# A two-layer hybrid decoder trunk on one core: both gate panels ahead of the branch panels, and the merged sum turned by halves

## The diff under test

In closing ssd and mla both gate panels now come before the branch panels: gate 0, y turned over, gate 1, branch 0, branch 1 (sgu keeps its order). The panel list, and so the loads, are reordered to match. The merged sum is turned over by halves: the first half inside `br_mla1`, after its second piece, the second half between `out0`'s first two pieces and `out1`'s. The out-projection runs by halves of K: pieces 0 and 1 of `out0`, then 0 and 1 of `out1`, then 2 and 3 of `out0`, then 2 and 3 of `out1`. The turned sum goes to `hT_hi`/`hT_lo`, not to `yT_hi`/`yT_lo`. PE waits for the turned tiles by their banks' semaphores (`given`), and the small copy at L1835 that signalled them falls away. `release` of `out0`'s slot now stands between the last piece of `out0` and piece 2 of `out1`.

```diff
-        for n in range(2):
-            out += [(f"gate_{br}{n}", "in", C_GATE + D * b + N * n, N), (f"br_{br}{n}", br, N * n, N)]
+        gates = [(f"gate_{br}{n}", "in", C_GATE + D * b + N * n, N) for n in range(2)]
+        sums = [(f"br_{br}{n}", br, N * n, N) for n in range(2)]
+        out += [gates[0], sums[0], gates[1], sums[1]] if br == "sgu" else gates + sums
...
-    j += closing("mla")
-    j += [f"mT{t}{h}" for h in range(2) for t in range(NT)]
+    j += [x for i in BOTH_GATES_FIRST[:4] for x in closing_part("mla", i)]
+    j += ["mT00", "mT10"] + closing_part("mla", 4) + ["mT01", "mT11"]
...
+BOTH_GATES_FIRST = (0, 1, 3, 2, 4)
...
+EARLY_PIECES = {"mT00": (("br_mla1", 0), ("br_mla1", 1)), "br_mla10": (("br_mla1", 2), ("br_mla1", 3)),
+                "mT01": (("out0", 0), ("out0", 1)), "out00": (("out1", 0), ("out1", 1), ("out0", 2), ("out0", 3)),
+                "out10": (("out1", 2), ("out1", 3))}
...
-                for i in range(5):
-                    close_part("mla", i, o, lambda t: passed(pe, "o_made", (4, 12)[t]))
-                for hh in range(2):
-                    passed(pe, "gated", 10 + 2 * hh)
-                    for t in range(NT):
-                        turn_over(f"mT{t}{hh}", [merged[:, t, c * P:(c + 1) * P] for c in range(4 * hh, 4 * hh + 4)])
-                passed(pe, "yT_lo_made", 16)
-                project("out0", ysplit)
-                project("out1", ysplit)
-                release()
+                for i in BOTH_GATES_FIRST:
+                    close_part("mla", i, o, lambda t: passed(pe, "o_made", (4, 12)[t]),
+                               (lambda r: turn_merged(0) if r == 1 else None) if i == 4 else None)
+                merged_split(0)
+                out0 = project("out0", hsplit, 2)
+                turn_merged(1)
+                out1 = project("out1", hsplit, 2)
+                merged_split(1)
+                out0(2, 4)
+                release()
+                out1(2, 4)
                 release()
...
                 turned("yT_mla", yT_hi, yT_lo, halves("yT_mla"))
                 merge("mla", 0)
+                turned("mT", hT_hi, hT_lo, halves("mT")[:2])
                 merge("mla", 1)
-                turned("mT")
+                turned("mT", hT_hi, hT_lo, halves("mT")[2:])
```

More of the change, by code:

```diff
@@ L110, in closing_part @@
     return [f"{what}_{br}{n}{t}" for t in range(NT)]
+BOTH_GATES_FIRST = (0, 1, 3, 2, 4)
 def closing(br):
[L114 removed]
+    return [x for i in BOTH_GATES_FIRST for x in closing_part(br, i)]
 GROUPS = [(0, 4 * q, 4) for q in range(4)] + [(1, 2 * q, 2) for q in range(8)]
@@ L155 @@
 WHOLE = ("uq", "ukv")
[L156 to L163, removed]
-    for job in JOBS:
[L165 to L183, removed]
@@ L186, with piece_order @@
-NEEDED, USED = pieces_needed()
+EARLY_PIECES = {"mT00": (("br_mla1", 0), ("br_mla1", 1)), "br_mla10": (("br_mla1", 2), ("br_mla1", 3)),
+                "mT01": (("out0", 0), ("out0", 1)), "out00": (("out1", 0), ("out1", 1), ("out0", 2), ("out0", 3)),
+                "out10": (("out1", 2), ("out1", 3))}
+def piece_order():
+    order, before_job = [], {}
+    use_of = {p[0]: use for use, p in enumerate(PANELS)}
+    for job in JOBS:
+        name, last = job[:-1], job[-1]
+        if job.startswith("xbc"):
+            n = int(last)
+            now = [(f"xbc{n // 2}", 2 * (n % 2)), (f"xbc{n // 2}", 2 * (n % 2) + 1)]
+        elif job in EARLY_PIECES:
+            now = EARLY_PIECES[job]
+        elif last == "0" and name in use_of and name not in WHOLE:
+            now = [(name, r) for r in range(4)]
+        else:
+            now = []
+        order += [(use_of[p], r) for p, r in now]
+        before_job[job] = len(order)
+    return order, before_job
@@ new lines, with pieces_used @@
+MIXER_PIECES, NEEDED = piece_order()
+assert len(MIXER_PIECES) == len(set(MIXER_PIECES)) == 4 * (len(PANELS) - len(WHOLE))
+def pieces_used():
+    used, counted = {}, 0
+    for c, (use, r) in enumerate(MIXER_PIECES):
+        name = PANELS[use][0]
+        ends = name.startswith("xbc") and r % 2 or r == 3
+        counted += not ends
+        if not ends:
+            used[c] = ("piece", counted)
+        elif name.startswith("xbc"):
+            used[c] = ("job", f"xbc{2 * int(name[3:]) + r // 2}")
+        else:
+            used[c] = ("job", name + "1")
+    return used
@@ L879, in split_piece, with project @@
                     return mixer_piece(c)[2:]
-                def project(name, lhs):
+                def project(name, lhs, upto=4, between=None):
                     s, _, width = panel(name)
                     banks = [bank(f"{name}{t}") for t in range(NT)]
-                    for r in range(4):
-                        hi, lo = split_piece()
-                        for t in range(NT):
[L888 to L899, removed]
-                            release()
-                    unreleased.append((s, bank_full, L * len(JOBS) + turn[0]))
@@ L904, in close_part @@
+                    quarters(0, upto)
+                    return quarters
+                def close_part(br, i, y, ready, between=None):
                     if i == 1:
```

78 lines of the change are left out of this document (55 added, 23 removed).

## What the kernel has to compute

```python
h = RMSNorm(x);  P = h @ W_in
x = x + W_out( sum_i sigmoid(G_i) * (branch_i(P_i) @ W_br_i) )    # i = ssd, sgu, mla
x = x + FFN(RMSNorm(x))     # dense SwiGLU in layer 0, top-2-of-8 SwiGLU experts in layer 1
```

## Baseline

| | us |
|---|---|
| median of 3 runs | 2078.32 |
| lowest and highest of them | 2078.29, 2082.77 |
| the profiled execution | 2086.88 |
| its span | 2085.1 |
| PE busy in it | 1973.6 (95%) |
| DVE, ACT busy | 1527.7 (73%), 1260.8 (60%) |

### Profiler output for the unedited kernel

The page is one execution under the profiler, slowest core; times in us unless marked ns, Lnnn a source line. Parts: engine busy times, 40 slices in busy tenths (PEclk is TensorE's granted clock), DMA queues, the critical chain, the costliest instruction groups (busy, mean ns, idle before and its releaser), DMA issues.

```text
span 2085.1 us, 24081 instructions
## 1 busy us (share of the span) xinstructions
PE 1973.6 (95%) x9456; PEld 1634.9 (78%) x9456; DVE 1527.7 (73%) x1906; ACT 1260.8 (60%) x1588; POOL 1.2 (0%) x9
## 2 busy tenths in 40 slices
PE   6898999979998898999979999999999999999998
PEld 6687877768887687877768888888888888888787
DVE  6667564554438567564559889898988989989897
ACT  5665463344335665463347777677767767777675
POOL 0000000000000000000000000000000000000000
PEclk9999997999998999997979999999999999999999
DMA  7344432435535344332389999899999999999891
GB/s 229 127 138 145 138 121 81 161 121 184 179 126 185 124 130 151 130 122 81 121 308 374 344 353 376 324 375 347 350 358 341 375 331 367 349 353 375 308 376 71
DMA packets 220037, 497.84 MB, mean 239 GB/s; under 512 B 8630, under 2 KB 14996, under 8 KB 219668
## 3 DMA queue, kind: packets, MB, share of 16 engines
q1 hardware_dynamic: 219924, 496.29, 66.4%
HBM read 495.22 MB, written 1.05 MB: 238 GB/s over the span
## 4 chain that ended last, share of the span: by engine, by line
PE 88%; DVE 6%; ACT 4%; issue 2%; DMA 0%; POOLq 0%; SPq 0%; DVEq 0%; PEldq 0%; ACTq 0%
PE ps L836 12%; PE ps L838 12%; PE ps L837 12%; PE ps L892 7%; PE ps L893 6%; PE ps L894 6%; PE ps L827 6%; PE ps L829 6%; PE ps L828 6%; PE ps L1133 2%; PE ps L807 1%; PE ps L783 1%; PE ps L1145 1%; PE ps L936 1%; PE ps L935 1%
## 5 line engine op out<-in xcount | busy, mean ns | idle before, releaser
L1530 DVE TENSOR_TENSOR w_lo<-piece,w_hi 128x1024 fp32r<-128x1024 f32 (+1 forms) x742 | 854.7, 1212 | 93.9 <-ACT w_hi L1194 93.8
L1194 ACT ACTIVATE w_hi<-piece 128x1024 fp32r<-128x1024 f32 (+1 forms) x742 | 731.5, 1047 | 81.5 <-PE ps L829 37.9
L836 PE MATMUL ps<-w_hi,xg_hi 128*128 128x512 f32 x896 | 354.9, 396 | 4.9 <-DVE xg_lo L2023 3.1
L1588 DVE TENSOR_TENSOR w_lo<-piece,mixer_hi 128x1024 fp32r<-128x1024 f32 (+1 forms) x192 | 229.1, 1215 | 168.7 <-ACT mixer_hi L1243 168.5
L838 PE MATMUL ps<-w_hi,xg_lo 128*128 128x512 f32 x896 | 350.1, 391 | 0.0
L837 PE MATMUL ps<-w_lo,xg_hi 128*128 128x512 f32 x896 | 349.7, 390 | 0.0
L1243 ACT ACTIVATE mixer_hi<-piece 128x1024 fp32r<-128x1024 f32 (+1 forms) x192 | 197.6, 1049 | 203.9 <-PE ps L894 167.6
L827 PE MATMUL ps<-w_hi,hid_hi 128*128 128x512 f32 x536 | 209.4, 391 | 1.5 <-DVE hid_lo L1564 1.5
L829 PE MATMUL ps<-w_hi,hid_lo 128*128 128x512 f32 x536 | 208.8, 390 | 0.0
L828 PE MATMUL ps<-w_lo,hid_hi 128*128 128x512 f32 x536 | 208.6, 389 | 0.0
L836 PEld LDWEIGHTS ps<-w_hi,xg_hi 128*128 128x128 f32 x896 | 168.9, 189 | 39.1 <-DVE xg_lo L2023 3.3
(11 more groups left out here) (270 smaller groups left out, 2598.5 us busy)
## 6 DMA issues: line engine op xcount, KB each, us to landing
piece<-in_moe_w_gate SPq DMA_DIRECT2D x56, 2048.0 KB, 8.1
piece<-in_moe_w_up SPq DMA_DIRECT2D x56, 2048.0 KB, 8.3
piece<-in_moe_w_down SPq DMA_DIRECT2D x56, 2048.0 KB, 8.5
piece<-in_w_in SPq DMA_DIRECT2D x30, 2048.0 KB, 9.1
piece<-in_ffn_w_gate SPq DMA_DIRECT2D x5, 2048.0 KB, 7.8
piece<-in_ffn_w_up SPq DMA_DIRECT2D x5, 2048.0 KB, 7.9
piece<-in_ffn_w_down SPq DMA_DIRECT2D x5, 2048.0 KB, 8.2
piece<-in_w_br_ssd SPq DMA_DIRECT2D x4, 2048.0 KB, 8.5
```

The source lines that it names most:

```text
L836: pe.matmul(b, a_hi, hi[:, cs_], start=(kk == 0), stop=False)
L1194: act.activation(hi, slots[s][:, at_:at_ + n], ACT.Copy).then_inc(S["hi_made"], 1)
L1530: dve.tensor_tensor(w_lo[s][:, at_:at_ + n], slots[s][:, at_:at_ + n], hi.bitcast(F32), ALU.subtract).then_inc(S["lo_made"], 1)
L1588: dve.tensor_tensor(lo, value, hi.bitcast(F32), ALU.subtract).then_inc(S["mixer_lo_made"], 1)
```

## A guess before measuring

PE bounds the kernel: 24.9 us of idle time plus 10.8 of slow clock, less 2 x 1.0 for DVE's lag and 0.6 for `release`, gives 33.1 us off 2078.3, so 2045 us, range 2040 to 2057.

## Measured

The kernel now needs 1.6% less time.

The changed kernel takes 2046.36 us (median of 4 runs, 2041.92 to 2053.02), the kernel before beside it 2078.95 us (4 runs, 2078.29 to 2082.77). The ratio is 0.9839, with a 95% interval from 0.9818 to 0.9859: 32.6 us less, where 33.1 were forecast; the interval allows 29 to 38. The profiled execution took 2053.02 us, with a span of 2050.8.

The account below looks back on a forecast made before the run.

Parts of the forecast that it names:

- The bound: Whole kernel: PE carries 88% of the span, so only PE's own time or idle time taken out pays.
- Idle time, 24.9: PE's waits for turned y of ssd and mla and around the merged sum's turn go: 12.43 us a layer, 24.9 together.
- Covers: Behind each turn and merge, other panels or pieces keep PE busy until results are ready, 3.1 us to spare per merge.
- DVE's lag, 1.0 a layer: Closing ssd: weight pieces come late behind DVE's key work, giving back about 1.0 us a layer, bounds 0 and 5.4.
- `release`, 0.3 a layer: Behind `out0`, PE's queue waits for its own last matmul before `out1`'s piece 2: 0.3 us a layer, 0.6 in all.
- Clock, 10.8: Slow matmul stretches behind the waits for ssd, mla and layer 0's merged sum go with the idle time: 10.8 us.
- Its own range: Whole kernel: 2041 to 2050 us, with DVE lag 0 to 2.5 a layer and slow stretches elsewhere 3 us either way.
- The clock that does not come back: Rival: each turn is still followed by a slow stretch, only idle time is gained, 22.3 us, 2056 us; chance 0.08.
- DVE in the wait's place: Rival: in closing ssd PE waits for weight pieces and the clock falls again; 22.9 us gained, 2055 us; chance 0.11.
- The half clock that persists: Rival: clock stays low from the merged sum's first turn to the mixer's end, 48.6 us more, 2094 us; chance 0.02.
- The rule set against the change: At the turns, four a layer instead of three: transposes don't count as busy, so turns without idle could cost slow stretches.
- slow stretches elsewhere: In attention and the tail, outside the changed places: half-clock stretches may fall 3 us either way.

Follow-up runs that it names:

- c_cover: The changed kernel, but PE waits for ssd's split y in front of gate panel 1, where nothing needs it; 2060.26 us, ratio 0.9905.
- v_next: The changed kernel with DVE's key scaling moved behind the weight pieces and `release` one piece later; 2041.82 us, ratio 0.9817.
- p_ssd: The changed kernel with only closing ssd in the new order, mla and the merged sum in the old one; 2063.6 us, ratio 0.9929.
- p_half: The changed kernel keeping only the merged sum's turn and the out-projection by halves, all branches closed in the old order; 2072.0 us, ratio 0.9971.
- p_mla: The changed kernel with only closing mla in the new order, ssd in the old one and the merged sum turned whole; 2075.2 us, ratio 0.9988.
- c_turns: The changed kernel with each transpose of ssd's and mla's y done three times; 2056.41 us, ratio 0.9901.
- d_both: p_ssd with each transpose of mla's y done three times and PE's wait behind that turn kept; 2063.18 us in one run.
- c_wait: The changed kernel, but PE waits before the last mla branch panel until the first half's merge is done; 2055.16 us, ratio 0.9882.
- whole_again: The changed kernel unaltered, run again beside its three parts; ratio 0.983, 31.7 us less than the kernel before.

## Afterwards

### Why the prediction was right, step by step

**The bound** (PE, and only its own time counts) held: the change of the four stretches is the idle and half-clock time that left PE's rows.

**Idle time, 24.9.** All four kinds of wait are gone in both layers. c_cover brings ssd's back and its stretch with it.

**Covers.** Gate panel 1 starts at once behind both turns. The first merge ends at 370.5 and the turn starts at 373.59, the second ends at 382.45 and the turn starts at 385.53: 3.1 us to spare each, as forecast. ACT's lead for `out0`'s piece 2 ended 1.5 us before the turn, where 1.7 was said. No bank and no load waited.

**DVE's lag, 1.0 a layer.** The forecast put 0.3 at gate panel 1's piece 3 and 0.7 at branch panel 0's first. The rows show 0.22 and 0.39, but they understate it: the stretch lost 1.03 us, by v_next, which has no such wait. Each of these two waits cost PE its row and about 0.2 us more: for the first, from 204.74 the next matmul starts 0.62 later instead of 0.23 with a wait of 0.22 listed, and the one after that 0.34 later.

**`release`, 0.3 a layer.** 397.28 to 397.82 is 0.54 instead of 0.23, 0.31 lost; with the slower restart 0.38, by v_next. The list of waits doesn't have it; only 0.14 us lie between the end of the one matmul (397.68) and the start of the next.

**Clock, 10.8.** In the four stretches it came back in full: the sum of their changes, 33.6, is the forecast's 33.1, which holds with the 10.8 in it and not without. But the assumption behind it, that each slow stretch belongs to its wait, was too simple. It held in p_ssd and p_half. p_mla took away a wait and the slow stretch behind it and got one behind the next wait in layer 1, where the kernel before had none. The change leaves no wait of this kind in these places, so it was spared that.

**What was luck.** The 10.8 was counted in one execution, and a slow one: it has 133 us at half clock by the table's formula, where the mean of 35 runs is 121. The stretch of the old closing ssd is 44.87 us there in both layers, but 43.5 and 43.6 in one layer each of p_half and p_mla, whose order is the same. And the untouched stretches happened to cancel to 0.65 us. So the forecast's sum is borne out, not its half a us. Its own range, with both ends added up, is 2040 to 2051, not 2041 to 2050.

**The rivals.** The clock that does not come back (2056) and DVE in the wait's place (2055) fell by the windows at 1.00 and by 1.03 us of lag; the interval of the ratio ends at 2050 us. The half clock that persists fell with them. The rule set against the change: behind every turn of the changed kernel, and behind turns of 5.4 us in c_turns, the granted clock is 1.00. The Trainium skill, "TensorE: Matmul & The Clock Gate", Part 4, says that a transpose does not count as busy in the way that a matmul does. If that lets the clock fall as idle time does, c_turns and d_both don't agree for these float32 transposes: the granted clock behind 5.4 us of them is 1.00 in 4 of 4 places, and in 2 of 2 with 1.75 us of idle time on top.

**The scatter.** I allowed 3 us either way for slow stretches elsewhere. Attention alone, which no kernel here changes, took 106.6 to 113.7 us in layer 0 over twelve profiles. The shortest (c_wait) had a mean granted clock of 0.97 in it, the longest (whole_again) 0.88.

### What to carry over

Put work that doesn't need a result between its making and its use, and check who supplies that work: here DVE's weight pieces were 1 us late, not the result itself. Count the half clock behind a wait of about 2 us as likely, not certain: the same wait drew it in one layer and not in the other, and one wait less gave its idle time and, in one of its two layers, no clock. When totals scatter by several us, cut the traces at common instructions and compare stretches.

### What the runs showed of the hardware

- TensorE's half clock (1.2 GHz against 2.4) followed idle time, not float32 transposes: 5.63 us idle between panels brought it in 2 of 2 places, 5.4 us of transposes in none of 4, and with 1.75 us idle behind them in none of 2.
- Near 2.3 us of idle time it is not certain: the same 1.91 us turn and 2.37 us wait drew it in layer 0 and not in layer 1 of one execution.
- A wait cost TensorE more than its row says, by 0.2 to 0.3 us (0.22 and 0.39 listed, 1.03 lost; 2.32 listed, 2.50 and 2.65 lost).
- Stretches that no edit touches differ by their half clock from one execution to the next: the same attention work in layer 0 took 106.6 us at a mean granted clock of 0.97 and 113.7 us at 0.88.
